# Upper and lower halves of the last four head blocks taken straight from PSUM

### What does this kernel compute?

```python
def trunk_layer(x, ple, past, li, ...):
    h = rms_norm(x, g_mix)
    (aq, ak, av, bq, bk, bv, ccq, cckv, ckr, dq, dk, dv, dfl) = jnp.split(h @ w_in, offs, axis=-1)
    ...
    oa = window_attention(...)                       # group A, ALiBi, sinks
    ob = diff_attention(...)                         # group B, two softmax maps
    oc = mla_attention(q_nope, q_rope, k_nope, kr_all, kv[..., C_NOPE:], qpos[None], kpos)
    logf = jax.nn.log_sigmoid(dfl.astype(jnp.float32) + d_bf.astype(jnp.float32))
    ...
    cum_f = jnp.cumsum(logf_all, axis=1)
    od = forgetting_attention(dq, with_past(6, dk), with_past(7, dv), cum_f[:, p_len:], cum_f, qpos[None], kpos)
    od = od.reshape(bsz, t, GROUP_WIDTH)

    x = x + jnp.concatenate([oa, ob, oc, od], axis=-1) @ w_out
    x = x + jnp.square(jax.nn.relu(rms_norm(x, g_mlp) @ w_up)) @ w_down
    x = x + (ple.astype(x.dtype) @ w_ple) * jax.nn.sigmoid(rms_norm(x, g_ple) @ w_ple_gate)
    return x, (new_ak, new_av, bk, bv, ckv, kr, dk, dv, logf)
```

### Which lines change?

ScalarE's copy of the transposed heads of jobs 6 and 7 now goes to `hhi` (rounded on the way) instead of `hid`. VectorE then subtracts that block from the same PSUM bank and writes the difference to a new buffer, `hlast`, which lies on `proj_ac`. The blocks of job 6 are split so between jobs 6 and 7, ahead of the transposes of queries and keys of job 7, and those of job 7 behind its attention. TensorE waits for VectorE's difference of job 6 where it waited for ScalarE's copy before job 7, and, in the last product, ahead of the fourth output block of the first unit. The two copies and the difference in SBUF are gone, and the stores of group D are waited for behind the last split.

```diff
--- before.py
+++ after.py
@@ -105,7 +105,6 @@
         prob = sb("prob", [128, 4, 960])
         probT = sb("probT", [128, 704])
         xhi = sb("xhi", [128, KB, TOK], f32r, at)
-        htmp = sb("htmp", [128, 4, TOK], f32r, at + 4 * KB * TOK)
         xlo = sb("xlo", [128, KB, TOK], f32r, at + 4 * KB * TOK)
         assert at + 8 * KB * TOK <= top[0]
         at = top[0]
@@ -142,6 +141,7 @@
         acc = sb("acc", [128, TOK + 64])
         at = top[0]
         proj_ac = sb("proj_ac", [128, 3, 768], at=at)
+        hlast = sb("hlast", [128, 4, TOK], f32r, at)
         t0 = sb("t0", [128, 2, TOK])
         t1 = sb("t1", [128, 2, TOK])
         pleh = sb("pleh", [128, 2, TOK], f32r)
@@ -708,6 +708,9 @@
             def x_block(k):
                 return xhi[:, k, :], xlo[:, k, :]
 
+            def last_block(k):
+                return hhi[:, OUT_K[1][1] + k, :], hlast[:, k, :]
+
             def hid_block(k):
                 return hhi[:, k, :], hlo[:, k, :]
 
@@ -968,8 +971,10 @@
                                 last = mm(ps[:, 0, t * 8:(t + 1) * 8], tri[0:rows, :], flog[0:rows, t, :], start=(n == 0), stop=True)
                         last.then_inc(fcum_full, 1)
                     fill(l, j, "prep")
-                    if j in (1, 2, 3, 7):
+                    if j in (1, 2, 3):
                         hold(hid_copied, l * 16 + 2 * j)
+                    if j == 7:
+                        hold(split_ready, l * 36 + 2)
                     if g in "AB":
                         hold(kc_loaded, 16 * (l * KC[-1] + KC[j]))
                         hold(group_ready, l * 4 + "ABCD".index(g) + 1)
@@ -980,11 +985,11 @@
                 for c in range(4):
                     if c == 1:
                         hold(wout_added, (l + 1) * 2 * KB)
-                    gemm_chunk(l, TAIL0 // RING, c % 2, c, lambda k: hid_block(OUT_K[1][1] + k), units=2, first=2 * c,
+                    gemm_chunk(l, TAIL0 // RING, c % 2, c, last_block, units=2, first=2 * c,
                                before_unit=((lambda u: hold(split_ready, l * 36 + 2 * u + 2)) if c == 0 else
                                             (lambda u: transpose_embeddings(l) if u == 1 else None) if c == 2 else None),
 
-                               before_last=(lambda: hold(hid_copied, (l + 1) * 16)) if c == 0 else None)
+                               before_last=(lambda: hold(split_ready, l * 36 + 4)) if c == 0 else None)
                     if c == 2:
                         hold(pleT_copied, l + 1)
                 with pe.Fori(0, FG) as g:
@@ -1169,7 +1174,8 @@
                     upper_halves(l, TAIL0 // RING, (0, 1))
                 for fb in range(2):
                     act.wait_ge(oT_full, l * 16 + 2 * j + fb + 1)
-                    A(hid[:, 2 * j + fb, :], ps[:, 4 - fb, 0:TOK], ACT.Copy).then_inc(hid_copied, 1)
+                    dst = hhi if GROUPS[j] == "D" else hid
+                    A(dst[:, 2 * j + fb, :], ps[:, 4 - fb, 0:TOK], ACT.Copy).then_inc(hid_copied, 1)
 
             act.wait_ge(cleared, 1)
             with act.Fori(0, DEPTH) as l:
@@ -1264,6 +1270,13 @@
                                            op0=ALU.mult, op1=ALU.subtract)
                     V.scalar_tensor_tensor(out=xw[:, b, TOK:XW], in0=x[:, b, 256:TOK], scalar=g, in1=head[:, 256:TOK],
                                            op0=ALU.mult, op1=ALU.subtract).then_inc(xsplit, 1)
+
+            def split_heads(l, j):
+
+                for fb in range(2):
+                    dve.wait_ge(hid_copied, l * 16 + 2 * j + fb + 1)
+                    V.tensor_tensor(hlast[:, 2 * (j - 6) + fb, :], ps[:, 4 - fb, 0:TOK], hhi[:, 2 * j + fb, :].bitcast(f32),
+                                    ALU.subtract).then_inc(split_ready, 1)
 
             def first_squares(l):
 
@@ -1588,19 +1601,16 @@
                         V.tensor_scalar(Q[:, 0:2, :, HD + 1], fcum[:, 5:7, sel], HD ** 0.5, None, ALU.mult)
                         V.tensor_scalar(Q[:, 2:3, :, HD + 1], fcum[:, 4:5, sel], HD ** 0.5, None, ALU.mult)\
                             .then_inc(ext_ready, 1)
+                    if j == 7:
+                        dve.wait_ge(stored["C"], 16 * N_STORED["C"] * (l + 1))
+                        split_heads(l, 6)
                     prep(l, j)
                     filled(l, j, "prep")
                     attention(l, j)
                 assert count[0] < STEPS - 40
 
-                for g in "CD":
-                    dve.wait_ge(stored[g], 16 * N_STORED[g] * (l + 1))
-                for i in range(2):
-                    dve.wait_ge(hid_copied, l * 16 + 14 + 2 * i)
-                    own, tmp = slice(OUT_K[1][1] + 2 * i, OUT_K[1][1] + 2 * i + 2), htmp[:, 2 * i:2 * i + 2, :]
-                    done(V.tensor_copy(tmp, hid[:, own, :]))
-                    done(V.tensor_tensor(hlo[:, own, :], hid[:, own, :], tmp.bitcast(f32), ALU.subtract))
-                    V.tensor_copy(hhi[:, own, :], tmp.bitcast(f32)).then_inc(split_ready, 2)
+                split_heads(l, 7)
+                dve.wait_ge(stored["D"], 16 * N_STORED["D"] * (l + 1))
                 for c in range(4):
                     if c == 2:
                         dve.wait_ge(pleT_full, l + 1)
```

### What does the profiler show before the change?

How to read it: one execution, slowest core, us unless ns; L and a number is a source line. 1 busy time by engine, 2 the same in 40 slices (tenths; PEclk the granted TensorE clock), 3 DMA queues, 4 the chain that set the end, 5 groups by cost and what they waited for, 6 DMA issues and landing times.

```text
span 3661.7 us, 58682 instructions
## 1 busy us (share of the span) xinstructions
PE 3414.7 (93%) x20676; PEld 3069.6 (84%) x20676; DVE 1432.6 (39%) x2291; ACT 1124.3 (31%) x1614; POOL 1899.1 (52%) x1189
## 2 busy tenths in 40 slices
PE   7998988899999999998989998888999999999988
PEld 5676755599999999998967776556999999999988
DVE  5334544474042240426352345344730423304263
ACT  2333322233333333332333332222333333333322
POOL 4554200067666676676565541001676676666664
PEclk9999988899999999999989999888999999999999
DMA  5333412144454444443343333221444444444433
GB/s 166 104 110 100 122 52 67 56 138 150 144 150 150 141 153 145 147 153 138 117 130 103 118 89 107 57 67 64 139 153 139 150 152 143 150 144 150 150 121 121
DMA packets 295722, 453.09 MB, mean 124 GB/s; under 512 B 36336, under 2 KB 111344, under 8 KB 294832
## 3 DMA queue, kind: packets, MB, share of 16 engines
q1 hardware_dynamic: 295328, 448.66, 38.9%
q0 software_dynamic: 144, 0.87, 0.1%
HBM read 435.54 MB, written 14.06 MB: 123 GB/s over the span
## 4 chain that ended last, share of the span: by engine, by line
PE 83%; DVE 8%; issue 5%; ACT 2%; DMA 1%; SPq 0%; POOL 0%; DVEq 0%; ACTq 0%; POOLq 0%
PE ps L687 18%; PE ps L686 18%; PE ps L685 18%; PE ps L743 5%; PE ps L780 4%; PE ps L746 4%; PE ps L768 4%; PE ps L745 3%; PE ps L849 2%; DMA ring<-in_w_in 1%; DVE ssq L1333 1%; PE ps L884 1%; ACT prob L1110 1%; PE ps L818 1%; DVE xhi L1283 1%
## 5 line engine op out<-in xcount | busy, mean ns | idle before, releaser
L649 POOL TENSOR_TENSOR wlo<-ring,whi 128x1024 fp32r<-128x1024 f32 x600 | 1479.1, 2467 | 1326.6 <-ACT whi L1095 1326.6
L1095 ACT ACTIVATE whi<-ring 128x1024 fp32r<-128x1024 f32 x600 | 635.1, 1060 | 1431.8 <-PE ps L687 1431.8
L685 PE MATMUL ps<-xhi,wlo 128*128 128x320 f32 x2560 | 802.7, 314 | 23.1 <-issue 19.9
L686 PE MATMUL ps<-xlo,whi 128*128 128x320 f32 x2560 | 797.6, 312 | 0.0
L687 PE MATMUL ps<-xhi,whi 128*128 128x320 f32 x2560 | 797.5, 312 | 0.0
L685 PE MATMUL ps<-hhi,wlo 128*128 128x320 f32 x2176 | 661.9, 304 | 15.7 <-DVE hhi L1603 9.9
L687 PE MATMUL ps<-hhi,whi 128*128 128x320 f32 x2176 | 674.6, 310 | 0.0
L686 PE MATMUL ps<-hlo,whi 128*128 128x320 f32 x2176 | 671.9, 309 | 0.0
L636 POOL TENSOR_TENSOR rlo<-ring,whi 128x256 fp32r<-128x256 f32 (+2 forms) x576 | 416.3, 755 | 392.5 <-ACT whi L1079 392.1
L685 PEld LDWEIGHTS ps<-xhi,wlo 128*128 128x128 f32 x2560 | 486.8, 190 | 28.4 <-issue 26.7
L686 PEld LDWEIGHTS ps<-xlo,whi 128*128 128x128 f32 x2560 | 487.1, 190 | 1.0 <-issue 0.4
(11 more groups left out here) (239 smaller groups left out, 3227.4 us busy)
## 6 DMA issues: line engine op xcount, KB each, us to landing
ring<-in_w_up SPq DMA_DIRECT2D x256, 512.0 KB, 3.7
ring<-in_w_down SPq DMA_DIRECT2D x256, 512.0 KB, 3.5
ring<-in_w_in SPq DMA_DIRECT2D x120, 512.0 KB, 3.5
ring<-in_w_out SPq DMA_DIRECT2D x64, 512.0 KB, 4.0
ring<-in_w_ple_gate SPq DMA_DIRECT2D x64, 512.0 KB, 3.5
xsave<-x SPq DMA_DIRECT2D x8, 640.0 KB, 7.4
x<-xsave SPq DMA_DIRECT2D x8, 640.0 KB, 5.2
ring<-in_w_in SPq DMA_DIRECT2D x16, 288.0 KB, 2.8
```

What stands on the lines that cost most here:

```text
L649: nc.gpsimd.tensor_tensor(wlo[:, s, :], ring[:, s, :], whi[:, s, :].bitcast(f32), ALU.subtract)\
L685: mm(out, lo[:, k, cols], xh, start=start, stop=False)
L686: mm(out, hi[:, k, cols], xl, start=False, stop=False)
L1095: A(whi[:, s, :], ring[:, s, :], ACT.Copy).then_inc(hi_ready, 1)
```

### How long did it take before?

| | before |
|---|---|
| median of 3 runs, us | 3658.19 |
| profiled execution, its own time, us | 3663.53 |
| its span, us | 3661.7 |
| mean granted clock of TensorE | 0.951 |
| TensorE busy, us (share) | 3414.7 (93%) |
| VectorE busy, us (share) | 1432.6 (39%) |
| ScalarE busy, us (share) | 1124.3 (31%) |
| GpSimd busy, us (share) | 1899.1 (52%) |
| TensorE's share of the chain that ended last | 83% |

### What happened to the run time?

Change in run time: -0.37%.

The changed kernel took 3643.82 us (median of 12 runs, 3632.43 to 3653.65) beside 3656.32 us for the kernel before (12 runs, 3641.78 to 3669.2). The ratio is 0.9963 with a 95% interval of 0.9946 to 0.9979, so 13.5 us of 3656.3 are gone (0.0037 x 3656.3), with an interval of 7.7 to 19.7 us.

The account below looks back on a forecast made before the run. TensorE was taken to set the time, idling 9.86 us over both layers; the clock takes part back, leaving 4.9 to 9.9 us, up to 2.8 more in layer 0, likeliest 7.5: 3650.7 us, range 3643 to 3657.

Parts of the forecast that it names:

- how the wait would close: Before the last four blocks' first product: job 6 split before job 7, two PSUM differences of about 0.48 us for job 7.
- the clock's part in it: Behind job 7's transposes: the clock's fall isn't caused by idle time; unchanged low stretches would cut the gain to 4.9 us.
- the likeliest size, 7.5 us: Whole kernel: likeliest gain, between 4.9 us with low stretches unchanged and up to 9.9 us with the clock back earlier.
- most favourable case: Whole kernel: earlier work brings the clock back earlier, gaining up to 9.9 us, and up to 2.8 us more in layer 0.
- both waits would go nearly whole: TensorE's idle time between job 7's last transposes and the next product, 5.28 and 4.58 us, would nearly all go.
- The differences of job 6 hid behind filler products: Between jobs 6 and 7: VectorE's differences of job 6 should hide behind filler products; no size was given.
- The step that failed: Layer 0's wait: the clock falls to half near 729.5, hardly after idling began, so idle time isn't its cause.
- half of it at worst: If the low clock stretches stay as they are, earlier work runs at half speed and the gain is 4.9 us.
- the most that the forecast had allowed there: Layer 0's start: 5.28 us of idle time, plus up to 2.8 us if the clock returns earlier.
- everything behind the first chunk shift along unchanged: Additions, splits and MLP start from the first chunk's end and should shift along; no size was given.
- the way to a slower kernel: Following chunks: VectorE's x splitting meets GpSimd's `wlo` work, TensorE waits some 6 us more per layer, about 3662 us; chance 0.04.

### Why was the prediction wrong?

The changed kernel took 3643.82 us, a ratio of 0.9963 (0.9946 to 0.9979) to the kernel before: about 13.5 us faster. The forecast was 3650.7 us, in a range of 3643 to 3657 us, with 0.70 on a move of less than 0.3%; it moved by 0.37%. The direction was right, and so was how the wait would close, but the clock's part in it was wrong, and the likeliest size, 7.5 us, was little more than half of what came. That the time still lies just inside the range, 0.8 us above its lower end, is no merit of the sum, whose most favourable case was a gain of 12.7 us (9.9 + 2.8).

The main cause of the gain is that TensorE no longer idles between the last transposes of the attention and the product behind them. Before, it idled 5.28 us in layer 0 and 4.58 us in layer 1, until VectorE had made two copies and a difference in SBUF; in the changed kernel it idles not at all there. Put back alone, with the rest of the change kept, 5.3 us of idle time per layer brought the kernel back to a ratio of 0.9995 (0.998 to 1.001), and the stage from the first of these transposes to the first product of the MLP to its length of before (41.48 us, with the change 34.60 us, in layer 0).

- That both waits would go nearly whole was right. The first product now starts 0.94 us behind the start of the transposes (730.86 - 729.92), before 6.46 us (734.03 - 727.57), so 5.52 us in layer 0 are gone. The differences of job 6 hid behind filler products, as forecast.
- The step that failed: "A mean of 0.62 from 728 to 734.1 fits a fall to the half level (1.2 GHz) near 729.5, hardly after the idle time began, so the idle time isn't its cause". From this the sum had the clock take part of the 9.86 us of idle time back: half of it at worst (4.9 us of gain), 2.4 us at the likeliest (7.5 us). The runs showed the opposite sign. With the idle time gone the granted clock was 1.00 at this place in both layers, and the first chunk took 7.07 us instead of 9.65 in layer 0 and of 8.61 in layer 1. With the idle time put back the clock fell again in both (mean 0.57 in the wait). (One fall, in layer 1 of the kernel before, came ahead of the wait, so the idle time didn't cause that one.) With the idle time kept but filled with 32 extra products, it stayed at 1.00 through the wait and the first chunk (7.60 us in layer 0). So the gain at the start was the idle time and the slow products together: 5.52 + 2.58 = 8.10 us in layer 0, the most that the forecast had allowed there (5.28 + 2.8), and 5.52 + 1.54 = 7.06 us in layer 1, where it had counted no slow work.
- The Trainium skill ("TensorE: Matmul & The Clock Gate", What's actually happening) says that "the default state is throttled, and activity releases the throttle". The filled wait agrees: the same place had a mean clock of 0.56 idle and 1.00 filled.
- The forecast let everything behind the first chunk shift along unchanged. About 1.3 us per layer didn't. VectorE's work from the end of the first chunk to the start of the fourth sets the pace there, without a pause: from its first two `xhi` to the end of `plel`, behind which the fourth chunk starts 0.55 us later in both kernels, it took 17.04 us before (744.41 to 761.45) and 18.30 us after (738.65 to 756.95). TensorE's chunks two and three went from 18.32 to 19.57 us with it. GpSimd now makes six lower halves in one run of 14.26 us, and VectorE's first two `xhi` take 3.88 us beside it, where they took 0.68 us in a pause of GpSimd (the first row below). Of these 3.2 us most is made good later, where two other `xhi` now take 0.68 us and took 2.82 us before (the second row); 1.26 us remain. The low clock in this stretch (mean 0.91) cost next to nothing: TensorE was through with chunk three just as VectorE let the fourth begin. So 8.10 - 1.25 = 6.85 us were left at the start of the fourth chunk. The forecast had named this, VectorE's splitting of x falling together with GpSimd's work, as the way to a slower kernel, at some 6 us per layer; it was a fifth of that.

```profile
744.41 0.68 DVE L1283 TENSOR_SCALAR xhi<-x,gains 128x320 fp32r<-128x320 f32 x2
...
755.99 2.82 DVE L1283 TENSOR_SCALAR xhi<-x,gains 128x320 fp32r<-128x320 f32 x2
```

- In layer 1 the stage became 7.42 us shorter (42.05 to 34.63). There the fourth chunk also gained 1.64 us (8.65 to 7.01): before, it too had run partly at the half clock, behind a wait. This term the forecast didn't have. Both layers together, from the profiles: 11.04 us up to the start of the first product, 4.12 us in the first chunks and 1.67 us in the fourth, less 2.53 us in chunks two and three, which makes 14.3 us.
- Moving the split of the first pair ahead, with the copies in SBUF kept, gave nothing that the times can show (3655.79 us, ratio 0.9996, 0.9978 to 1.0014), and 2.1 us in the two stages together: the wait reappeared one unit later, 4.16 us long. The halves straight from PSUM are what ends it. They are two differences of 0.49 us each, where the SBUF way took 1.02, 2.86 and 2.44 us one after the other.

What made those copies so slow can be read in the kernel before. Its timeline has the same instructions twice in layer 0, first beside GpSimd's `wlo` work (until 736.1), then without it:

```profile
728.48 2.86 DVE L1602 TENSOR_TENSOR hlo<-hid,htmp 128x640 fp32r<-128x640 f32 x1
...
731.44 2.44 DVE L1603 CAST hhi<-htmp 128x640 fp32r<-128x640 f32 x1
...
736.49 0.82 DVE L1602 TENSOR_TENSOR hlo<-hid,htmp 128x640 fp32r<-128x640 f32 x1
...
737.42 0.49 DVE L1603 CAST hhi<-htmp 128x640 fp32r<-128x640 f32 x1
```

The differences from PSUM take the same time with GpSimd at work (four of them) and without (the other four); the line's own view in the changed kernel, minimum, median and maximum in ns:

```profile
L1278 DVE TENSOR_TENSOR hlast<-ps,hhi x8: 478/489/492, 683.1 to 2534.0; 128x320 fp32r<-128x320 f32 x8
```

The Trainium skill ("GPSIMD Engine Reference", Specifications) states that GpSimd's SBUF interfaces are shared with VectorE, with contention from instructions of VectorE with two SBUF inputs or in a mode that takes two ports. The trace agrees in that both SBUF forms stretch beside GpSimd's work, the difference with two SBUF inputs 3.5 times and the copy 5 times, and the form with one input in PSUM doesn't; that the copy is of the second kind no run here shows.

### What carries over to other kernels?

Where TensorE waits for a short chain of VectorE copies beside GpSimd's work, read the operands from PSUM, where such an instruction kept its 0.49 us. Split earlier what can be split earlier, but look at what the next unit waits for: moving only the first pair moved the wait. Price an idle time of TensorE with the slow products behind it (here 5.3 us of idle time cost 6.8 us per layer), and don't call the clock independent of the idle time because its fall shows early.

### What did the runs show that was not expected?

- The fall of the clock shows very early in the idle time. A mean of 0.57 over the 5.30 us of the wait that was put back is a fall some 0.7 us behind its start (2 x 0.07 x 5.30), and in layer 1 of the kernel before even the transposes ahead of the wait were slow (1.87 us against 1.18). That one fall the idle time can't have caused; the clock stayed low through the wait and into the first chunk. Nor does a fall need a wait of 5 us. In the changed kernel, within layer 0's attention, TensorE was busy for 4.37 of 6 us, with no wait over 1.3 us, and then the clock fell:

```profile
646.00:652.00 6.00, 4.37 (x31) 2.97 (x29) 3.21 (x12) 3.63 (x14) 0.00 (x0) 1.00 0.28 90
652.50:660.00 7.50, 7.50 (x19) 4.76 (x19) 2.50 (x9) 1.63 (x6) 0.00 (x0) 0.54 0.00 0
```

Still, behind the last transposes the five profiles have an idle wait four times, each with a low clock, and a busy TensorE six times, each with a full clock in the 3 us that follow. How much the light work ahead adds isn't settled.
- A clock kept up at one wait can fall at the next. With the first wait filled, the fourth chunk behind the next wait took 8.61 us instead of 7.05 in layer 0, and most of the 2 us won was gone. It isn't a rule: in layer 1 of the kernel before, the first and the fourth chunk were both slow (8.61 and 8.65 us).
- The rest of the kernel varies between executions by some 15 us (1761.2 to 1776.7 us for one stretch in five profiles, in which the change moves only job 6's two differences). A single pair of profiles, 19.7 us apart, overstates this change by 6 us.
